# Moving the copy of the first expert's tokens ahead of the round-count load, and the zeroing of spare expert rows behind a later transfer

### Which function is being tuned?

```python
def moe_ffn(h, w_router, b_router, w1, w3, w2):
    s = jax.nn.sigmoid((h @ w_router).astype(jnp.float32))
    ...
    _, idx = lax.top_k(jnp.where(in_group, sb, NEG_INF), TOP_K)
    wsel = jnp.take_along_axis(s, idx, axis=-1)
    wsel = wsel / jnp.sum(wsel, axis=-1, keepdims=True)
    gates = jnp.sum(jax.nn.one_hot(idx, N_EXPERTS, dtype=jnp.float32) * wsel[..., None], axis=-2).astype(h.dtype)
    hid = jax.nn.silu(jnp.einsum('bnd,edf->bnef', h, w1)) * jnp.einsum('bnd,edf->bnef', h, w3)
    return jnp.einsum('bnef,efd->bnd', hid * gates[..., None], w2).astype(h.dtype)

def reference(...):
    for l in range(DEPTH):
        ...
        xs = xs + g1 * mix
        xs = xs + g2 * moe_ffn(modulate(xs, norm2[l], sh2, sc2), w_router, b_router, w1[l], w3[l], w2[l])
```

### What was edited?

Three pieces of work change places; no arithmetic changes.

- ScalarE and VectorE copy `tokens0` before they wait for `routed`, so before they load the number of rounds.
- TensorE waits for the eight PSUM banks before it waits for `routed` and loads the number of rounds.
- In layer 0, GpSimd issues the zeroing of the later rounds' rows behind the context outputs and the load of `n2q`; before, it came ahead of them.

```diff
@@ GpSimd
                 for g in range(2):
                     pool.dma_start(b_ada2[:, g, :], ada_bias[:, 1 + g, :].unsqueeze(1).broadcast_to((4, 32, 512)))\
                         .then_inc(ada2_in.sem, 16)
-                if l == 0:
-                    for e in EDGES:
-                        pool.dma_start(h_d.rearrange("(e r p) d -> e r p d", e=NE, r=ROUNDS)[e, 1:],
-                                       y_d[(NE - 1) * P:NE * P, :].unsqueeze(0).broadcast_to((ROUNDS - 1, P, D)))\
-                            .then_inc(later_zeroed, 16)
 
                 copied(pool, l, ("p5", 4), ("p7", 4))
...
                 pool.dma_start(n2q[0:64, :], A["norm2"][bass.ds(l, 1)].rearrange("a (j n) -> (a j) n", j=2)
                                .unsqueeze(1).broadcast_to((2, 32, 512))).then_inc(n2q_in.sem, 16)
+
+                if l == 0:
+                    for e in EDGES:
+                        pool.dma_start(h_d.rearrange("(e r p) d -> e r p d", e=NE, r=ROUNDS)[e, 1:],
+                                       y_d[(NE - 1) * P:NE * P, :].unsqueeze(0).broadcast_to((ROUNDS - 1, P, D)))\
+                            .then_inc(later_zeroed, 16)
@@ TensorE
                 pick_tokens(3)
                 pick_tokens(4).then_inc(psum_full, 1)
 
+                for b in range(8):
+                    pe.wait_ge(psum_copied[b], plan.freed_by[l][b])
+
...
                     pe.wait_ge(routed.sem, routed.at(l, 1))
                     pe.sem_inc(passed, 1)
                     n_rounds = pe.value_load(rounds_i[0:1, 0:1], min_val=1, max_val=5)
-                    for b in range(8):
-                        pe.wait_ge(psum_copied[b], plan.freed_by[l][b])
                     with pe.Fori(0, n_rounds):
@@ ScalarE
                 logits_copy(1)
                 logits_exp(1)
+                act.activation(hs[:, 0, 512:1024], filled(act, l, "tokens0")[:, 512:1024], ACT.Copy)\
+                    .then_inc(bank_of(l, "tokens0"), 1)
...
                     n_rounds = act.value_load(rounds_i[0:1, 0:1], min_val=1, max_val=5)
-                    act.activation(hs[:, 0, 512:1024], filled(act, l, "tokens0")[:, 512:1024], ACT.Copy)\
-                        .then_inc(bank_of(l, "tokens0"), 1)
@@ VectorE
                 link(V(r_gate, r_gate2[:, 0], r_gate2[:, 1], ALU.add))
+                dve.tensor_copy(hs[:, 0, 0:512], filled(dve, l, "tokens0")[:, 0:512]).then_inc(bank_of(l, "tokens0"), 1)
+
...
                     n_rounds = dve.value_load(rounds_i[0:1, 0:1], min_val=1, max_val=5)
-                    dve.tensor_copy(hs[:, 0, 0:512], filled(dve, l, "tokens0")[:, 0:512]).then_inc(bank_of(l, "tokens0"), 1)
                     with dve.Fori(0, n_rounds):
```

### What does the profiler show before the change?

The page is one execution under the profiler, slowest core; times in us unless marked ns, Lnnn a source line. Parts: engine busy times, 40 slices in busy tenths (PEclk is TensorE's granted clock), DMA queues, the critical chain, the costliest instruction groups (busy, mean ns, idle before and its releaser), DMA issues.

```text
span 1210.3 us, 13524 instructions
## 1 busy us (share of the span) xinstructions
PE 1136.1 (94%) x4288; PEld 606.8 (50%) x4288; DVE 512.2 (42%) x1236; ACT 272.7 (23%) x633; POOL 253.8 (21%) x336
## 2 busy tenths in 40 slices
PE   4899999899999899999999999989999989999996
PEld 0456767455444444444445576645544444444442
DVE  0225453765237333243241535466723553343326
ACT  0311121455011211111141112144601111111111
POOL 1544100531124200000343510054112230000022
PEclk9899999999999999999999999999999989999998
DMA  9859531794406899998676852178400489999954
GB/s 341 328 129 384 161 157 55 287 351 177 174 0 220 325 366 365 361 381 317 224 294 218 320 166 76 35 259 320 152 18 1 160 300 375 358 376 367 356 187 192
DMA packets 63558, 291.41 MB, mean 241 GB/s; under 512 B 9697, under 2 KB 10849, under 8 KB 47569
## 3 DMA queue, kind: packets, MB, share of 16 engines
q1 hardware_dynamic: 33344, 190.87, 42.7%
q0 software_dynamic: 22960, 79.00, 18.9%
q10 hardware_dynamic: 7200, 20.87, 4.4%
HBM read 240.31 MB, written 56.98 MB: 246 GB/s over the span
## 4 chain that ended last, share of the span: by engine, by line
PE 84%; DMA 6%; DVE 4%; issue 2%; POOL 2%; ACT 1%; SPq 0%; DVEq 0%; ACTq 0%; POOLq 0%
PE ps L1593 17%; PE ps L1148 12%; PE ps L1448 11%; PE ps L1612 8%; PE ps L1116 5%; PE ps L1109 4%; PE ps L1383 3%; DMA arena<-in_w 2%; PE ps L1062 2%; PE ps L1413 2%; PE ps L1393 2%; PE ps L1582 2%; DMA arena<-in_x_all 2%; PE ps L1644 2%; PE ps L1540 1%
## 5 line engine op out<-in xcount | busy, mean ns | idle before, releaser
L1593 PE MATMUL ps<-arena 128*128 128x512 f32 x512 | 227.2, 597 | 4.7 <-DVE arena L2635 3.5
L1593 PEld LDWEIGHTS ps<-arena 128*128 128x128 f32 x512 | 97.4, 191 | 128.0 <-issue 123.4
L1148 PE MATMUL ps<-arena 128*128 128x320 f32 x560 | 156.7, 432 | 0.0
L1448 PE MATMUL ps<-arena 128*128 128x512 f32 x320 | 140.4, 594 | 2.4 <-issue 2.4
L1148 PEld LDWEIGHTS ps<-arena 128*128 128x128 f32 x560 | 105.0, 190 | 42.6 <-issue 1.0
L1612 PE MATMUL ps<-arena 128*128 128x512 f32 x256 | 115.5, 594 | 3.5 <-issue 3.5
L2635 DVE COPY arena<-ps 128x512 f32<-128x512 f32 x32 | 22.1, 692 | 218.6 <-PE ps L1582 218.6
L1448 PEld LDWEIGHTS ps<-arena 128*128 128x128 f32 x320 | 59.5, 190 | 74.6 <-issue 74.6
L1612 PEld LDWEIGHTS ps<-arena 128*128 128x128 f32 x256 | 46.1, 190 | 50.2 <-issue 50.2
L1007 POOL DMA_DIRECT2D arena<-expert_in x28 | 14.9, 533 | 264.9 <-PE ps L1582 264.6
L946 POOL TENSOR_SCALAR arena<-arena 128x384 f32<-128x384 f32 (+1 forms) x48 | 49.5, 1033 | 46.6 <-DVE arena L2426 45.3
(11 more groups left out here) (311 smaller groups left out, 1552.4 us busy)
## 6 DMA issues: line engine op xcount, KB each, us to landing
arena<-in_w SPq DMA_DIRECT2D x96, 1024.0 KB, 9.7
arena<-in_w_ada SPq DMA_DIRECT2D x48, 1024.0 KB, 7.0
expert_in<-arena POOLq DMA_DIRECT2D x2, 8192.0 KB, 29.8
expert_out<-arena ACTq DMA_DIRECT2D x30, 512.0 KB, 8.0
arena<-expert_in POOLq DMA_DIRECT2D x28, 512.0 KB, 10.0
arena<-in_w_t SPq DMA_DIRECT2D x10, 1024.0 KB, 14.5
arena<-in_w_out SPq DMA_DIRECT2D x8, 1024.0 KB, 6.3
arena<-mod_rows POOLq DMA_DIRECT2D x16, 512.0 KB, 9.2
```

Source lines behind the costliest of these rows:

```text
L1148: ins = mm(out[:, 0:HALF], lhs[:, k, :], rhs[:, k, :], start=(first and k == 0), stop=(last and k == 3), skip_group_check=True)
L1448: ins = mm(out[:, n * 512:(n + 1) * 512], yT[:, k, t * P:(t + 1) * P], w[k // 2][:, k % 2, n * 512:(n + 1) * 512], start=(k == 0), stop=(k ...
L1593: ins = mm(out, hsT[b][:, k, :], w[:, k, :], start=(k == 0), stop=(k == KD - 1))
```

### How long did it take before?

| | |
|---|---|
| time, median of 3 runs | 1212.23 us (1212.09 to 1213.64) |
| the profiled execution's own time | 1212.09 us |
| its span in the trace | 1210.3 us |
| TensorE matmuls busy | 1136.1 us, 94% of the span |
| VectorE, ScalarE, GpSimd busy | 512.2, 272.7 and 253.8 us |
| share of TensorE in the chain that ended last | 84% |
| mean granted clock of TensorE | 0.984 |

### What was expected?

It took TensorE's idle stretches before the first transposes as on the path, since the experts behind keep TensorE busy. Layer 0 1.2 us slower and layer 1 0.3 us faster sum to +0.9 us: 1213.1 us, range 1209.0 to 1216.5 us.

### Did it help?

Slower: a run takes 0.8% more time than it did.

The changed kernel takes 1221.66 us (1220.7 to 1223.38) beside 1212.72 us for the kernel before on the same chip: a ratio of 1.008, interval 1.0065 to 1.0095, so 0.8% slower. The profiled execution took 1224.39 us, 2.7 us above that median, with a span of 1222.0 us. 1.3 us of the 11.7 us between its span and that of the kernel before lie ahead of anything that the change touches.

The account below looks back on a forecast made before the run.

Parts of the forecast that it names:

- the mechanism: Switch to the experts: TensorE's count load runs after the copy wait; layer 0 1.2 us slower, layer 1 0.3 us faster.
- the moved zeroing would cause no wait: Zeroing moved from about 143 to 213 us meets DMA engines 71% busy; no wait expected, as weight loads run ahead.
- DMA share of 0.71: How busy the DMA engines were in the stretch at about 213 us where the zeroing was moved: 71%.
- several chunks ahead: Weight loads at the zeroing's new place, about 213 us, were said to run several chunks early, so no wait.
- TensorE's load of the round count behind the wait for the copy of expert 0's tokens: Switch to the experts, both layers: the load no longer runs beside the copy wait, adding some 1.2 us in each.
- the clock: A 2.6 us idle stretch in layer 0 could make the granted clock fall, worth 2 to 3 us more.
- The rival for the other side: Short TensorE load, layer 1 idle like layer 0's, clock stays: saves 1.5 and 2.5 us, 1208.2 us; chance of faster 0.17.

### Why was the prediction wrong?

The prediction was 1213.1 us, no change to speak of; the measured time is 1221.66 us, above its range. At the switch to the experts it had the mechanism right but 0.9 us in place of about 3, and it dismissed the moved zeroing, which made most of the loss.

**The step that failed: that the moved zeroing would cause no wait.** The argument was a DMA share of 0.71 at the new place and weight loads that run several chunks ahead. With the zeroing moved alone the kernel took 1218.88 us beside 1212.18, and that is the main cause: of the 9 us, about 6 (ratio 1.0047, 1.003 to 1.0064) are this. Two things were missed.

- *How far ahead the loads run, in us.* In the changed kernel TensorE had finished what stood before the fourth pair of layer 0's modulation weights at 236.4 us (the pair began at 241.99, behind 5.61 us of idle time). The first load of the pair was issued at 217.03 us: 19.4 us of slack. "Several chunks" was never turned into that number and held against the time of a load.
- *How long a load takes beside this zeroing.* The 0.71 was a mean over 16 engines. The zeroing doesn't use 16: moved further back, to where nothing ran beside it, it held the share at 0.48 for 20 us, in packets of 65.6 KB (and cost nothing there, 1212.6 us beside 1212.18). That first load of the pair, 1 MB issued beside it, landed 24.8 us later, where the loads of 205 to 246 us took at most 8.0 us before. 24.8 us are 5.4 more than the slack, and TensorE stood idle for 5.6 us. The granted clock was 0.66 from 240 to 250 us, and the lag behind the kernel before grew from 1.3 us, which it had before the change acts, to 9.5 us.

With the zeroing at the place of the changed kernel, but the 128 rows as its outermost dimension, the loads took at most 13.6 us and the kernel 1211.54 us beside 1212.43. So it wasn't 4 MB at this place that did the harm, but the shape of the transfer: its outermost dimension was the 4 rounds, and two transfers together held 0.48 of the engines' time, which is that of eight. The Trainium skill, page "DMA: Bandwidth & Descriptors", section "Rules for kernel authors", says that a transfer whose outermost dimension has fewer than 16 entries, such as a leading broadcast of a few copies, is confined to at most as many engines as that. The trace agrees: twice 4 engines are those eight.

Why a load is slow beside it shows in the kernel before, where the zeroing at its old place lay beside one 1 MB load. The DMA queues from 152 to 165 us (packets, MB, share of 16 engines), the zeroing on q0, the load on q1:

```profile
q0 software_dynamic: 40, 2.62, 46.5%
q1 hardware_dynamic: 36, 0.29, 5.3%
```

The load's 8 KB packets went through nearly one for one with those of the zeroing, at 0.3 us each beside 2.4 us (share times 16 engines times 13 us, by the number of packets). An estimate from this: 1 MB is 128 packets, so 8 to an engine if they lie evenly on 16, and 8 turns of 2.7 us are 22 us; the load above took 24.8. The Trainium skill, page "DMA: Bandwidth & Descriptors", section "Queues, rings and completion order", says that an engine with work from several queues takes a whole packet of one before it turns to another. The trace agrees, if the packets that the profile counts are the page's. With the 128 rows outermost the zeroing changed both its number of engines and the size of its packets, so which of the two counts for more stays open.

The sign of it stood in the trace of the kernel before. From 140 to 176 us two loads of the same kind were issued, the first beside the zeroing, and their answer (line of the loads) reads:

```profile
DMA to landing us min/median/max: 7.6/15.8/23.9
```

23.9 us for 1 MB, where the loads of 205 to 246 us took 5.0 us in the median. It did no harm there, since TensorE was busy with projections until long after. The move carried it to where there were 19.4 us of slack.

**Right, but for its size: TensorE's load of the round count behind the wait for the copy of expert 0's tokens.** The prediction put it at 1.2 us in layer 0 and a gain of 0.3 us in layer 1. TensorE's transposes, its first work in the loop over the rounds, began 2.19 us after the copy in layer 0 in place of 0.70, so 1.5 us, and in layer 1 they began 3.19 us after the start of the instruction that writes the count in place of 3.38, a gain of 0.2 us.

**Named as a risk, and it came: the clock.** Behind 2.99 us of idle time ahead of the transposes in layer 0 the granted clock was 0.53 from 418 to 422 us, and the first expert's 16 matmuls took 10.18 us in place of 7.13. The prediction left these 2 to 3 us out of its sum as uncertain. It also took all idle time here to be on the path: 1.3 us of the lag was made up by the third expert, where the kernel before waited 1.13 us for tokens and the changed kernel didn't. With ScalarE's and VectorE's copies and TensorE's wait moved, and the zeroing left where it was, the kernel took 1215.41 us beside 1212.18 (ratio 1.0027); with the copies moved and TensorE's wait left in place, 1212.75 us. So it is TensorE's order that costs, about 3 us, and moving the copies costs nothing that the runs show. How the 3 us divide between the idle time, the clock and later waits for tokens stays open.

**The rival for the other side did not come about.** It was that the idle time of layer 1 shrinks to the 1.43 us of layer 0 and the clock stays up. With the copies alone moved, the idle time ahead of layer 1's transposes was 2.26 us instead of 3.04, not 1.43. The transposes still took 1.96 us, as at half the clock, and no gain was measured (ratio 1.0004, 0.9992 to 1.0016). What 1.43 us would have brought in layer 1 no run shows.

### What carries over to other kernels?

Before a background transfer is moved, hold two numbers against each other: the slack of the loads that it will lie beside (from issue to the engine's first need, in us), and the time of such a load beside that very transfer where it stands now. A mean DMA share doesn't stand for either; if the outermost dimension of the transfer is small, put a large one there. Ahead of a loop, let an engine load its trip count before it waits for the last producer, so that the load runs beside the wait.

### What did the runs show of the hardware that was not expected?

- A transfer from HBM to HBM with an outermost dimension of 4, issued twice, held the DMA share at 0.48 and moved 210 GB/s with nothing beside it; a late load was outstanding while the share was 0.49. Its 65.6 KB packets and a load's 8 KB packets went through nearly one for one (40 and 36 from 152 to 165 us in the kernel before), so a share of one half doesn't say that a load gets on.
- At the switches to the experts, behind 1.4 to 1.5 us of idle time the granted clock stayed at 1.00 (2.4 GHz); behind 2.26 to 3.1 us it was 0.50 to 0.70 over the next stretch of 4 us (1.2 GHz being 0.50), though TensorE was busy again.
- With the copies alone moved, TensorE's first transposes of layer 1 began 2.4 us after the write of the round count, when the copy had been done for 1.4 us (976.88, 977.94 and 979.30 us).
